# Attention: probabilities times values for 64 columns in place of 128, in a two-block transformer kernel

**Profile.** The page is one execution under the profiler, slowest core; times in us unless marked ns, Lnnn a source line. Parts: engine busy times, 40 slices in busy tenths (PEclk is TensorE's granted clock), DMA queues, the critical chain, the costliest instruction groups (busy, mean ns, idle before and its releaser), DMA issues.

```text
span 1458.5 us, 20730 instructions
## 1 busy us (share of the span) xinstructions
PE 1358.4 (93%) x7830; PEld 1192.6 (82%) x7830; DVE 819.8 (56%) x1330; ACT 632.2 (43%) x985; POOL 72.7 (5%) x128
## 2 busy tenths in 40 slices
PE   6968899999899899988999999989798899999998
PEld 5757779999787777767999999977676899999987
DVE  4447656666655344446556556477534656556646
ACT  4356644444443243344334334266443444344425
POOL 6005000000010000000000000000000001000000
PEclk9977999999999655597999999999759799999999
DMA  9561046666454200033775555255003476555432
GB/s 311 105 208 58 4 144 202 185 189 185 154 154 150 82 0 1 1 115 133 242 230 202 177 196 187 79 195 173 0 1 116 144 255 230 183 199 186 173 102 86
DMA packets 105558, 209.29 MB, mean 143 GB/s; under 512 B 8008, under 2 KB 49832, under 8 KB 105376
## 3 DMA queue, kind: packets, MB, share of 16 engines
q1 hardware_dynamic: 100192, 194.60, 39.6%
q0 software_dynamic: 5024, 12.75, 3.9%
q10 hardware_dynamic: 288, 1.23, 0.2%
HBM read 205.86 MB, written 2.69 MB: 143 GB/s over the span
## 4 chain that ended last, share of the span: by engine, by line
PE 84%; DVE 6%; ACT 4%; DMA 3%; issue 2%; SPq 1%; ACTq 0%; DVEq 0%; POOLq 0%
PE bank L1052 30%; PE bank L1063 18%; PE bank L684 18%; PE bank L779 5%; PE bank L768 3%; PE bank L760 3%; PE bank L615 2%; PE bank L759 2%; DMA ring<-in_w_uq 1%; PE bank L907 1%; PE bank L1526 1%; DMA arena<-cw_dram 1%; SPq L1361 1%; DMA gain_norm_mix_g<-in_norm_mix_g 1%; ACT x_high L657 1%
## 5 line engine op out<-in xcount | busy, mean ns | idle before, releaser
L1052 PE MATMUL bank<-x_high,parts 128*128 128x256 f32 x2560 | 483.0, 286 | 4.2 <-DVE parts L1119 4.2
L1052 PEld LDWEIGHTS bank<-x_high,parts 128*128 128x128 f32 x2560 | 411.5, 194 | 9.1 <-DVE parts L1119 4.2
L1052 PE MATMUL bank<-x_low,parts 128*128 128x256 f32 x1280 | 365.4, 285 | 0.0
L1063 PE MATMUL bank<-parts,hid_parts 128*128 128x512 f32 x1152 | 280.3, 393 | 4.6 <-DVE hid_parts L1148 4.6
L684 PE MATMUL bank<-weight_parts,x_high 128*128 128x512 f32 (+3 forms) x832 | 245.0, 379 | 23.4 <-DVE weight_parts L705 13.5
L1052 PEld LDWEIGHTS bank<-x_low,parts 128*128 128x128 f32 x1280 | 248.9, 194 | 3.5
L1063 PEld LDWEIGHTS bank<-parts,hid_parts 128*128 128x128 f32 x1152 | 211.4, 189 | 45.1 <-DVE hid_parts L1148 5.0
L684 PEld LDWEIGHTS bank<-weight_parts,x_high 128*128 128x128 f32 x832 | 155.2, 194 | 52.8 <-issue 15.8
L1119 DVE TENSOR_TENSOR parts<-ring,parts 128x2048 fp32r<-128x2048 f32 (+1 forms) x96 | 185.6, 1933 | 0.4
L1102 ACT ACTIVATE junk<-bank 128x256 f32<-128x256 f32 x96 | 36.9, 384 | 336.2 <-PE bank L1052 336.2
L705 DVE TENSOR_TENSOR weight_parts<-ring,weight_parts 128x1024 fp32r<-128x1024 f32 (+3 forms) x112 | 125.7, 1143 | 83.1 <-ACT weight_parts L702 82.7
(11 more groups left out here) (265 smaller groups left out, 1189.6 us busy)
## 6 DMA issues: line engine op xcount, KB each, us to landing
ring<-in_w_ff SPq DMA_DIRECT2D x64, 512.0 KB, 3.9
ring<-in_moe_w_gate SPq DMA_DIRECT2D x64, 512.0 KB, 3.7
ring<-in_moe_w_up SPq DMA_DIRECT2D x64, 512.0 KB, 4.5
ring<-in_moe_w_down SPq DMA_DIRECT2D x64, 512.0 KB, 5.6
ring<-in_w_in SPq DMA_DIRECT2D x16, 512.0 KB, 12.0
ring<-in_a_w_in SPq DMA_DIRECT2D x16, 512.0 KB, 4.7
arena<-cw_dram POOLq DMA_DIRECT2D x32, 256.0 KB, 4.9
ring<-in_ple_w_gate SPq DMA_DIRECT2D x16, 512.0 KB, 8.4
```

The lines of the kernel that those rows point to most:

```text
L1052: mm = nc.tensor.matmul(bank[:, b, q * 256:(q + 1) * 256], parts[:, u % 2, w, q * 1024 + k * P:q * 1024 + (k + 1) * P], x[:, k, :], start= ...
L1063: mm = nc.tensor.matmul(bank[:, 2 * t + half, :], hid_parts[:, u % 2, x, t * P:(t + 1) * P], parts[:, u % 2, w, 2048 + half * 512:2048 + ( ...
```

**Starting point.**

- time, median of 3 runs (lowest to highest): 1466.56 us (1440.91 to 1467.89)
- the profiled execution: its time, its span: 1460.18 us, 1458.5 us
- its mean granted TensorE clock: 0.899 of full speed
- TensorE matmul busy, weight load busy: 1358.4 us (93%), 1192.6 us (82%)
- VectorE busy, ScalarE busy: 819.8 us (56%), 632.2 us (43%)
- share of TensorE in the chain that ended last: 84%
- of it the value products (line 779), transposes (768), scores (759, 760): 5%, 3%, 2% and 3%

**Task.**

```python
p = jax.nn.softmax(logits, axis=-1)
out = jnp.einsum('bhqk,bkhd->bqhd', p, v.astype(jnp.float32))     # first block, causal heads
...
o_w = jnp.einsum('bgrqk,bgkd->bgrqd', p_w.astype(vwc.dtype), vwc)  # windowed heads of layer 2
...
o = (jnp.einsum('bgrqk,bgrqkld->bgrqd', p_sel, v_g)
     + jnp.einsum('bgrqk,bgld->bgrqd', p_own, vo))                 # block attention of layer 3
```

**Change tried.** The value product takes the head's own 64 columns of `v`, and writes 64 columns of the bank; four heads fill 256 columns in place of 512. VectorE's read of the banks follows. The weights of the product (`probT`), the waits and the order are the same.

```diff
-    value_banks = bank[:, 6:8, :].rearrange("p t (h x d) -> p t h x d", h=4, x=2)
+    value_banks = bank[:, 6:8, 0:4 * DIM].rearrange("p t (h d) -> p t h d", h=4)
...
-                mm = nc.tensor.matmul(bank[:, 6 + t, (n % 4) * P:(n % 4 + 1) * P], probT[:, n % 2, q * P:(q + 1) * P],
-                                      v[:, kt, at - 64:at + 64], start=start, stop=stop)
+                mm = nc.tensor.matmul(bank[:, 6 + t, (n % 4) * DIM:(n % 4 + 1) * DIM],
+                                      probT[:, n % 2, q * P:(q + 1) * P], v[:, kt, at:at + DIM], start=start, stop=stop)
...
-            nc.vector.tensor_tensor(to, value_banks[:, :, :, 1, :], shares, ALU.mult).then_inc(mixed, 1)
+            nc.vector.tensor_tensor(to, value_banks, shares, ALU.mult).then_inc(mixed, 1)
```

**Forecast.** TensorE was taken to set the pace, with weight loads the likelier limit of the value products. 48 heads at 0.2 us, about 10 us, and under 2 us for the first 16 took 1466.6 us to 1456 us, range 1425 to 1472 us.

**After the run.** New time over old: 1.0145, so slower.

The changed kernel takes 1471.19 us (median of 21 runs, 1465.5 to 1475.21); before, 21 runs gave 1466.56 us (1439.85 to 1470.76). The ratio is 1.0145, 95% interval 1.0107 to 1.0184; of before it counts only the five runs within 1.5% of its fastest, and between the medians the ratio is 1.003, between the means (1470.59 and 1462.84 us) 1.005. The change made the kernel a little slower, and none of its 21 runs is as short as the three shortest of before (1439.85 to 1445.42 us).

The account below looks back on a forecast made before the run.

Parts of the forecast that it names:

- Weight loads, not columns, set the pace of the value products: Value products in the attention heads: if loads are the limit, almost only a head's last record gets shorter, 0.1 us.
- columns as the limit: Value products: 64 columns less save about 0.10 us a record, 0.6 us a head; 48 heads give 29 us, 1436 us.
- The reading that it leaned on: Expert products: 256 columns cost 0.221 us each, 512 columns 0.243 us, so halving brought a tenth; hence leaning to loads.
- A saving of 0.2 us a head: Second and third layer's attention: 48 heads, mainly at half clock, save 0.2 us each, about 10 us.
- the first 16 heads: Heads outside the second and third layer: they run faster, so the change saves under 2 us there.
- From 1466.6 us this gives 1456 us: Whole kernel: about 10 us from 48 heads and under 2 us from the first 16 come off 1466.6 us.
- The half clock reaching into the first layer's second attention, 1490 us: First layer's second attention, at full clock before: TensorE does less, about 25 us of work doubles; slower by over 2% 0.04.

**Why the prediction was right or wrong.**

Forecast were 1456 us, 10 us faster; measured are 1471.19 us, 5 us slower by the medians. The direction was wrong. That the time still lies within the range (1425 to 1472 us) is luck: nothing in the sum stood for what lengthened it.

**The main cause of the measured outcome.** TensorE spends more time at the half clock (1.2 GHz). In the median of 23 runs of the changed kernel that was 321 us, against 295 us in the median of 24 runs of before (2 x (1 - mean clock) x span), and a microsecond at half clock costs about 0.41 us, as a line through the 23 runs gives it. By this estimate 26 x 0.41 = 10.7 us are lost against some 5.5 us saved in the heads (0.11 us in about 50 heads at half clock), 5 us net. It is a rough one: those 24 runs were not taken beside the changed kernel, and their median, 1463.3 us, lies 7.9 us below its own; beside it the medians differ by 4.6 us, the means by 7.7. The place is the end of an attention, where the two profiled executions differ by 4.0, 4.8 and 4.05 us, 12.9 us in all. With 128 columns the full clock comes back within the last heads, with 64 only behind the transposes that follow, or in the output projection: in the third layer at 1091.8 us, 1.8 us ahead of the last value product, against 1113.0 us, 10 us behind it. With the last four heads of each attention alone put back to 128 columns, the early return came back, and the time was 1461.19 us, level with the 1461.26 us of before; with 64 columns in the old places, run beside them, it was 1471.80 us (ratio 1.0136). With the 64 columns streamed twice into the new places, so that 128 are streamed again, the early return came back too, and the time was 1465.72 us, 2 us above the runs of before beside it (ratio 0.9975, 0.9902 to 1.0048).

**Weight loads, not columns, set the pace of the value products: right.** At half clock the loads step by 0.213 us with 64 columns as with 128. The other reading, columns as the limit, which gave 1436 us, is excluded. The Trainium skill, "TensorE: Matmul & The Clock Gate", section "LDWEIGHTS (loading the stationary operand)", lets a load's time go by the columns of the weights alone; an estimate by its formula is 128 / 1.2 = 107 ns. The trace is near it at full clock, where six loads of the changed kernel take 0.75 us, a step of (0.75 - 0.192) / 5 = 0.112 us; at half clock the measured step is 0.213 us, twice that estimate.

**The reading that it leaned on was wrong.** The prediction took 0.221 us for an expert product of 256 columns and 0.243 us for one of 512, and concluded that halving the columns brings a tenth, not a half. It had added the busy times of two groups that run at the same time (483.0 and 365.4 us). Taken together, the 3840 records of the kernel before (line 1052) are busy for 483.26 us:

```profile
0.00:1458.50 1458.50, 483.26 (x3840) 480.24 (x3840) 0.90 0.44 143
```

That is 0.126 us each, so halving brought about a half. That the loads were the limit in the value products all the same was luck, as far as this argument goes.

**A saving of 0.2 us a head: mis-sized.** The prediction priced a head at 0.1 us if loads are the limit and at 0.6 us if columns are, and took 0.2. Measured are 0.11 us (3.69 to 3.58), the price of the loads. It also counted the first 16 heads as faster ones; the first 8 ran at half clock like most others (0.50 from 130 to 146 us).

**"From 1466.6 us this gives 1456 us": the step that failed.** The sum took the clock as given: each row behind it was read at one level of the clock, and what fewer columns do to that level was put at nothing, though the prediction named it as the way to be slower. The runs showed it at 12.9 us at the ends of three attentions, more than the 5.5 us that the heads saved.

**The half clock reaching into the first layer's second attention, 1490 us: the right agent, the wrong place and size.** That attention kept the full clock (1.00 from 162 to 176 us) with 64 columns. The half clock lasted longer in front of it and behind the attentions of layers 2 and 3, and each of the three places took 4 to 5 us longer, where the prediction had about 25 us in one.

**A second part, seen in the spread, not traced.** Of kernels whose middle heads stream 128 columns, 11 of 61 runs are under 1450 us (6 of 45 of before, 2 of 10 with the columns doubled in the new places, 3 of 6 with only the last heads narrow); of those with 64 columns there, none of 33. In such runs the mean clock is higher (0.911 to 0.944 where it is on record), which is 38 to 138 us less of half clock than the 295 us above; none was profiled, so where is open. With 256 columns streamed for each value product, the clock was full through most of the attentions of layers 2 and 3, and the kernel took 1433.71 us; that fits. Which quantity the chip goes by, these runs do not settle.

**What to carry to other kernels.**

Before narrowing a matmul, see whether loads or columns set its step, by the starts of its records and loads, and never by adding the busy times of groups that run at the same time. Where loads set it, as here, fewer columns save time only once in a run of products. Then look at the granted clock of the stretch and just behind it: work that costs nothing can be what brings the full clock back, as the unread columns did here, and taking it away may cost more than the change saves. Where a stretch is busy throughout at half clock, that level is the first thing to attack.

**What the runs showed of the hardware.**

- TensorE can be busy without a gap and remain at half clock: in the changed kernel 20.00 of 20.00 us at 0.50 from 520 to 540 us, and so without a gap to 624 us. The Trainium skill, "TensorE: Matmul & The Clock Gate", section "What's actually happening", says that the gate is set by how busy the engine has been of late; by the profile's busy time that rule would have given the full clock here, and the measurement decides against that reading.
- Streaming the same 64 columns four times, which adds only products that nothing reads, made the kernel 2% faster than before (ratio 0.9806): a value record steps by (1.46 - 0.379) / 5 = 0.216 us at full clock with 256 columns, about the step of 64 columns at half clock, and the other groups of the head take 0.49 to 0.59 us in place of 0.79 to 1.06.
